# Queries and keys transposed by VectorE and DMA instead of TensorE, in one layer of a hybrid decoder

**Profiler page.** How to read it: one execution, slowest core, us unless ns; L and a number is a source line. 1 busy time by engine, 2 the same in 40 slices (tenths; PEclk the granted TensorE clock), 3 DMA queues, 4 the chain that set the end, 5 groups by cost and what they waited for, 6 DMA issues and landing times.

```text
span 326.8 us, 4308 instructions
## 1 busy us (share of the span) xinstructions
PE 321.4 (98%) x1667; PEld 269.3 (82%) x1667; DVE 226.1 (69%) x326; ACT 183.4 (56%) x260; POOL 20.8 (6%) x33
## 2 busy tenths in 40 slices
PE   8999999999999999999999999999999999999995
PEld 4887888887878889888888888888888888888884
DVE  4788899878975779867565575475655754856863
ACT  3796874589465639644554455355434553635842
POOL 4004440002400000000000000000000000000000
PEclk9999999999999999999999999999999999999999
DMA  7999675594765453576655656656566566560002
GB/s 218 391 296 321 209 223 171 153 359 144 241 207 183 131 193 127 197 222 182 210 188 189 189 173 212 189 185 197 189 192 194 190 194 191 177 203 9 0 34 96
DMA packets 27688, 61.83 MB, mean 189 GB/s; under 512 B 2266, under 2 KB 4372, under 8 KB 27668
## 3 DMA queue, kind: packets, MB, share of 16 engines
q1 hardware_dynamic: 27648, 61.56, 58.0%
q10 hardware_dynamic: 20, 0.01, 0.0%
HBM read 59.19 MB, written 2.36 MB: 188 GB/s over the span
## 4 chain that ended last, share of the span: by engine, by line
PE 95%; DVE 4%; ACT 0%; issue 0%
PE ps L1352 18%; PE ps L1078 17%; PE ps L1079 17%; PE ps L1082 17%; PE ps L1355 9%; PE ps L1102 3%; PE ps L1109 2%; DVE w_lo L633 1%; PE ps L1417 1%; PE ps L1418 1%; PE ps L1416 1%; PE ps L1130 1%; PE ps L1125 1%; PE ps L1372 1%; PE ps L1113 1%; PE ps L1228 1%
## 5 line engine op out<-in xcount | busy, mean ns | idle before, releaser
L966 DVE TENSOR_TENSOR w_lo<-w_raw,w_hi 128x1024 fp32r<-128x1024 f32 x56 | 68.5, 1225 | 55.9 <-ACT w_hi L587 55.8
L587 ACT ACTIVATE w_hi<-w_raw 128x1024 fp32r<-128x1024 f32 x56 | 59.3, 1060 | 74.3 <-PE ps L1355 40.2
L1352 PE MATMUL ps<-act_hl,w_hi 128*128 128x512 f32 x248 | 77.9, 396 | 0.0
L633 DVE TENSOR_TENSOR w_lo<-w_raw,w_hi 128x1024 fp32r<-128x1024 f32 x48 | 59.8, 1260 | 17.0 <-ACT w_hi L371 16.8
L371 ACT ACTIVATE w_hi<-w_raw 128x1024 fp32r<-128x1024 f32 x48 | 50.4, 1058 | 29.8 <-PE ps L1082 29.8
L1078 PE MATMUL ps<-w_hi,mix_hi 128*128 128x512 f32 x160 | 62.6, 391 | 0.0
L1079 PE MATMUL ps<-w_lo,mix_hi 128*128 128x512 f32 x160 | 62.4, 390 | 0.0
L1355 PEld LDWEIGHTS ps<-act_hl,w_lo 128*128 128x128 f32 x248 | 46.6, 188 | 10.9
L1082 PE MATMUL ps<-w_hi,mix_lo 128*128 128x512 f32 x160 | 50.0, 390 | 0.0
L1355 PE MATMUL ps<-act_hl,w_lo 128*128 128x256 f32 x248 | 48.8, 278 | 0.0
L1078 PE MATMUL ps<-w_hi,act_hl 128*128 128x512 f32 x96 | 38.7, 403 | 0.0
(11 more groups left out here) (230 smaller groups left out, 333.0 us busy)
## 6 DMA issues: line engine op xcount, KB each, us to landing
w_raw<-in_w_up SPq DMA_DIRECT2D x32, 512.0 KB, 4.3
w_raw<-in_w_down SPq DMA_DIRECT2D x32, 512.0 KB, 4.3
w_raw<-in_w_in SPq DMA_DIRECT2D x20, 512.0 KB, 5.4
w_raw<-in_w_out SPq DMA_DIRECT2D x8, 512.0 KB, 6.7
w_raw<-in_w_ple_gate SPq DMA_DIRECT2D x8, 512.0 KB, 4.4
w_raw<-in_w_in SPq DMA_DIRECT2D x4, 528.0 KB, 8.5
h<-in_x SPq DMA_DIRECT2D x2, 512.0 KB, 7.2
probs_via<-z SPq DMA_DIRECT2D x4, 192.0 KB, 3.3
```

The costliest lines, as they stand in the source:

```text
L587: nc.scalar.activation(halfmat(w_hi, v, 2), raw_half(v), ACT.Copy).then_inc(hi_done, 1)
L633: nc.vector.tensor_tensor(halfmat(w_lo, v, 2), raw_half(v), halfmat(w_hi, v, 2).bitcast(F32), ALU.subtract).then_inc(lo_done, 1)
L966: nc.vector.tensor_tensor(halfmat(w_lo, v, 2), raw_half(v), halfmat(w_hi, v, 2).bitcast(F32), ALU.subtract).then_inc(lo_done, 1)
L1352: nc.tensor.matmul(ps[:, bank + nt, :], wh[:, k, u], act_hl[:, 2 * j + k, :, :], start=j == 0 and k == 0, stop=False, skip_group_check=True)
```

**Old kernel.**

| what | value |
|---|---|
| time, median of 3 runs (lowest, highest) | 330.55 us (329.47, 331.37) |
| time of the profiled execution | 328.54 us |
| its span | 326.8 us |
| TensorE (PE) busy | 321.4 us, 98% |
| VectorE (DVE) busy | 226.1 us, 69% |
| ScalarE (ACT) busy | 183.4 us, 56% |
| GpSimd (POOL) busy | 20.8 us, 6% |
| granted TensorE clock, share of full speed | 0.999 |
| DMA traffic | 61.83 MB |

**Computes.**

```python
u = rms_norm(h, g_mix); z = u @ w_in
gq, gk, gv, gg, ga, mq, mk, mv = jnp.split(z, split_points, axis=-1)
log_a = jax.nn.log_sigmoid(ga @ w_gla_a2 + b_gla_a) / GLA_TAU
o_gla = gla_chunked(heads(gq), heads(gk), heads(gv), heads(log_a))
o_gla = rms_norm(o_gla, g_gla_out) * jax.nn.silu(gg)
q = rope(rms_norm(heads(mq), g_moba_q), positions)
k = rope(rms_norm(heads(mk), g_moba_k), positions)
o_moba = moba_attention(q, k, heads(mv))       # causal softmax, 4 heads of 128
h = h + jnp.concatenate([o_gla, o_moba], axis=-1) @ w_out
h = h + jnp.square(jax.nn.relu(rms_norm(h, g_ffn) @ w_up)) @ w_down
h = h + jax.nn.sigmoid(rms_norm(h, g_ple_gate) @ w_ple_gate) * rms_norm(p @ w_ple_proj, g_ple_emb)
```

**Patch.** Rotated queries and keys are transposed as squares by VectorE, written to DRAM and read back by DMAs on the queue of the weights; ScalarE then copies the landed queries side by side, and the scores read the landed keys with a stride. The scores stand behind halves 17 and 18 (before: 15 and 16), and the GLA products behind half 19 (before: behind 17, with 18 and 19 after them). VectorE's half 16 goes ahead of the GLA operands, the refinement of the queries' factor behind half 17, and the transpose of the softmax weights behind the states. Means for the queries, keys and the GLA output are taken in ScalarE's logarithm (its scale and bias), and VectorE takes them again where its refinement needs them. One more warm-up matmul is added.

```diff
-WARM_UP = (6, 2)
+WARM_UP = (6, 3)
-GLA_TURN, PROBS_TURN = 22, 30
+Q_TURN, K_TURN, GLA_TURN, PROBS_TURN = 17, 21, 23, 30
...
-        k_T = qk_T[:, HEADS * SEQ:].rearrange("p (h s) -> p h s", h=HEADS)
+        k_landed = qk_T[:, HEADS * SEQ:]
+        k_T = k_landed.rearrange("p (i h t f) -> p h t i f", i=4, h=HEADS, t=T)
...
 # DMA queue
+                    if v == Q_TURN:
+                        sp.wait_ge(q_squared, 1)
+                        turn_out(q_squares, q_via, q_out)
+                    if v == Q_TURN + 1:
+                        sp.wait_ge(q_out, 16 * 4)
+                        nc.sync.dma_start(q_landed, q_via.rearrange("j q i x -> (j q) (i x)")).then_inc(q_in, 16)
+                    if v == K_TURN:
+                        sp.wait_ge(k_squared, 1)
+                        turn_out(k_squares, k_via, k_out)
+                        sp.wait_ge(k_out, 16 * 4)
+                        nc.sync.dma_start(k_landed, k_via.rearrange("j q i x -> (j q) (i x)")).then_inc(k_in, 16)
...
 # ScalarE
+                if width:
+                    link(nc.scalar.activation(dst, src, ACT.Ln, scale=1.0 / width, bias=eps[:, 0:1]))
...
             split(12)
-            act.wait_ge(qkT_done, 1)
-            nc.scalar.activation(q_T.rearrange("p (a h) s -> p a (h s)", a=2), ps[:, 4:6, :], ACT.Copy).then_inc(qkT_copied, 1)
...
             group_out(2)
+            act.wait_ge(q_in, 16)
+            nc.scalar.activation(q_T.rearrange("p h (t i f) -> p (h t) i f", t=T, i=4),
+                                 q_landed.rearrange("p (i b f) -> p b i f", i=4, b=8), ACT.Copy).then_inc(q_side_by_side, 1)
             split(16)
-            act.wait_ge(qkT_done, 2)
-            nc.scalar.activation(k_T.rearrange("p (a h) s -> p a (h s)", a=2), ps[:, 6:8, :], ACT.Copy).then_inc(qkT_copied, 1)
...
 # VectorE
             rope_low(0, rope_q)
+            dve.wait_ge(qk_ready, 2)
+            nc.vector.transpose(q_squares.rearrange("p j (h t) f -> p t h j f", t=T),
+                                z[:, Z_MQ, :, :].rearrange("p t (h j f) -> p t h j f", h=HEADS, j=4)).then_inc(q_squared, 1)
...
             split(14)
-            dve.wait_ge(rough_qk, 1)
-            link(refine(rs_q[:, :], ss_q[:, :], nq[:, :]))
-
-            link(nc.vector.tensor_scalar(rs_q[:, :], rs_q[:, :], HD ** -0.5, None, ALU.mult))
+            dve.wait_ge(qk_ready, 6)
+            nc.vector.transpose(k_squares.rearrange("p j (h t) f -> p t h j f", t=T),
+                                z[:, Z_MK, :, :].rearrange("p t (h j f) -> p t h j f", h=HEADS, j=4)).then_inc(k_squared, 1)
             split(15)
+            split(16)
...
-            split(16)
             split(17)
+            link(nc.vector.tensor_scalar(ss_q[:, :], ss_q[:, :], 1.0 / HD, EPS, ALU.mult, ALU.add))
+            dve.wait_ge(rough_qk, 1)
+            link(refine(rs_q[:, :], ss_q[:, :], nq[:, :]))
...
             split(22)
-            dve.wait_ge(probs_ready, 2)
-            nc.vector.transpose(probs_squares.rearrange("p j b f -> p b j f"),
-                                probs.rearrange("p h (m j f) -> p (h m) j f", m=3, j=4)).then_inc(probs_squared, 1)
...
             last.then_inc(states_ready, 1)
+            dve.wait_ge(probs_ready, 2)
+            nc.vector.transpose(probs_squares.rearrange("p j b f -> p b j f"),
+                                probs.rearrange("p h (m j f) -> p (h m) j f", m=3, j=4)).then_inc(probs_squared, 1)
             split(23)
...
 # TensorE
-            head_transposes(0, 4)
-            for v in (10, 11, 12):
-                w_in_half(v)
-            w_in_half(13)
-            pe.wait_ge(qk_ready, 6)
-            head_transposes(1, 6)
-            w_in_half(14)
-            w_in_half(15)
...
+            for v in (10, 11, 12, 13, 14, 15):
+                w_in_half(v)
...
-            pe.wait_ge(qkT_copied, 2)
+            w_in_half(16)
+            w_in_half(17)
...
+            pe.wait_ge(q_side_by_side, 1)
+            pe.wait_ge(k_in, 16)
             scores(0)
             scores(1)
-            w_in_half(16)
+            w_in_half(18)
             scores(2)
             scores(3)
-            w_in_half(17)
+            w_in_half(19)
...
-            w_in_half(18)
-            w_in_half(19)
-
             pe.wait_ge(z_ready, 4)
```

More of the change, by code:

```diff
@@ L167, in build @@
         rs_o = sb("rs_o", [P, 8])
+        ms_o = sb("ms_o", [P, 8])
         one = sb("one", [P, 1])
+        eps = sb("eps", [P, 1])
         zeros = sb("zeros", [P, NW], BF16)
@@ L192, in build @@
         probs_T = work[:, :].rearrange("p (i b f) -> p i b f", i=4, b=3 * HEADS)
+        q_squares = z[:, Z_GG, :, :].rearrange("p t n -> p (t n)").rearrange("p (j b f) -> p j b f", j=4, b=8)
+        q_landed = z[:, Z_GV, :, :].rearrange("p t n -> p (t n)")
+        k_squares = gla_T[:, :, :].rearrange("p b s -> p (b s)").rearrange("p (j b f) -> p j b f", j=4, b=8)
+        k_via = nc.dram_tensor("k_via", (4, SQ, 4, 8 * SQ), F32, kind="Internal").ap()
+        q_via = nc.dram_tensor("q_via", (4, SQ, 4, 8 * SQ), F32, kind="Internal").ap()
         gla_via = nc.dram_tensor("gla_via", (4, SQ, 4, 8 * SQ), F32, kind="Internal").ap()
@@ L238, in build @@
         sq_ready, msq_ready, rough_qk, qk_ready = sem("sq_ready"), sem("msq_ready"), sem("rough_qk"), sem("qk_ready")
-        qkT_done, qkT_copied = sem("qkT_done"), sem("qkT_copied")
+        q_squared, q_out, q_in, q_side_by_side = sem("q_squared"), sem("q_out"), sem("q_in"), sem("q_side_by_side")
+        k_squared, k_out, k_in = sem("k_squared"), sem("k_out"), sem("k_in")
         gla_ops, gla_squared, gla_out, gla_in, gla_side_by_side = (
@@ L379, in link, with rough_rsqrt @@
                 act.wait_ge(act_chain, links[0])
-            def rough_rsqrt(dst, src, s):
-                link(nc.scalar.activation(dst, src, ACT.Ln))
+            def rough_rsqrt(dst, src, s, width=None):
+                if width:
+                    link(nc.scalar.activation(dst, src, ACT.Ln, scale=1.0 / width, bias=eps[:, 0:1]))
+                else:
+                    link(nc.scalar.activation(dst, src, ACT.Ln))
                 nc.scalar.activation(dst, dst, ACT.Exp, scale=-0.5).then_inc(s, 1)
@@ L453, in _ @@
             act.wait_ge(neg_abs_ready, 1)
-            act.wait_ge(ones_ready, 1)
+            act.wait_ge(ones_ready, 2)
             link(nc.scalar.activation(la_nabs[:, :, :], la_nabs[:, :, :], ACT.Exp))
@@ L472, in _ @@
             act.wait_ge(msq_ready, 1)
-            rough_rsqrt(rs_q[:, :], ss_q[:, :], rough_qk)
+            rough_rsqrt(rs_q[:, :], ss_q[:, :], rough_qk, HD)
             group_out(1)
@@ L478, in _ @@
             split(12)
-            act.wait_ge(qkT_done, 1)
-            nc.scalar.activation(q_T.rearrange("p (a h) s -> p a (h s)", a=2), ps[:, 4:6, :], ACT.Copy).then_inc(qkT_copied, 1)
             split(13)
             act.wait_ge(msq_ready, 2)
-            rough_rsqrt(rs_k[:, :], ss_k[:, :], rough_qk)
+            rough_rsqrt(rs_k[:, :], ss_k[:, :], rough_qk, HD)
             split(14)
@@ L529, in _ @@
             nc.scalar.activation(e[:, :, 0:NW], e_first, ACT.Copy).then_inc(pp_copied, 1)
-            act.wait_ge(o_ms, 1)
-            rough_rsqrt(rs_o[:, :], ss_o[:, :], o_rough)
+            act.wait_ge(o_ms, 2)
+            rough_rsqrt(rs_o[:, :], ss_o[:, :], o_rough, DV)
             split(26)
@@ L646, in _ @@
             nc.vector.memset(zeros[:, :], 0.0).then_inc(zeros_ready, 1)
+            nc.vector.memset(eps[:, :], EPS).then_inc(ones_ready, 1)
             nc.vector.memset(one[:, :], 1.0).then_inc(ones_ready, 1)
@@ L735, in mean_square @@
                 dve.wait_ge(sq_ready, i + 1)
-                link(nc.vector.tensor_reduce(ssd[:, :].rearrange("p (h t) -> p t h", h=HEADS),
-                                             squares.rearrange("p (t h d) -> p t h d", t=T, h=HEADS), AXIS_X, ALU.add))
-                mean_eps(ssd[:, :], ssd[:, :], HD, msq_ready)
+                nc.vector.tensor_reduce(ssd[:, :].rearrange("p (h t) -> p t h", h=HEADS),
+                                        squares.rearrange("p (t h d) -> p t h d", t=T, h=HEADS), AXIS_X, ALU.add).then_inc(msq_ready, 1)
             def rope_low(i, tab):
@@ L766, in _ @@
             dve.wait_ge(rough_qk, 2)
+            link(nc.vector.tensor_scalar(ss_k[:, :], ss_k[:, :], 1.0 / HD, EPS, ALU.mult, ALU.add))
             link(refine(rs_k[:, :], ss_k[:, :], nq[:, :]))
@@ L788, in _ @@
                                     src.rearrange("p t (a j f) -> p t a j f", a=2, j=4)).then_inc(gla_squared, 1)
-            split(16)
             split(17)
+            link(nc.vector.tensor_scalar(ss_q[:, :], ss_q[:, :], 1.0 / HD, EPS, ALU.mult, ALU.add))
+            dve.wait_ge(rough_qk, 1)
+            link(refine(rs_q[:, :], ss_q[:, :], nq[:, :]))
+            link(nc.vector.tensor_scalar(rs_q[:, :], rs_q[:, :], HD ** -0.5, None, ALU.mult))
             split(18)
@@ L875, in _ @@
                                                AXIS_X, ALU.add)
-                link(last)
```

(29 more changed lines are left out.)

**After the run.** The kernel now needs 1.1% more time.

The changed kernel takes 333.41 us (median of 4, 332.88 to 335.83) against 330.06 us of the kernel before (median of 4, 329.47 to 331.37). The ratio, taken over all the runs and not from the two medians, is 1.011, 95% interval 1.0075 to 1.0146: about 3.4 us slower. The profiled execution of after took 333.09 us with a span of 331.4 us, that of before 328.54 and 326.8. The profiled execution of before lies 1.5 us under its median, so the two spans differ by 4.6 us where the medians differ by 3.4.

The account below looks back on a forecast made before the run. The prediction took TensorE to bound the stage: 1.7 us saved on head transposes, about 1.5 us given back waiting for VectorE, near nothing in sum. Predicted 330.3 us, range 328.4 to 332.4.

Parts of the forecast that it names:

- ScalarE's copy of group 4 ends at 78.3 to 78.6 us, so the state products stay nearly in place: Before the state products: the copy ended at 78.40 us before the change and was expected at 78.3 to 78.6.
- The sum: TensorE arrives about 1.7 us earlier at the gated output's transposes and waits there: -1.7 + 1.5 us, near nothing.
- the strongest way to the slower side: Gated part's round trip queues behind the keys' and two weight loads; state products start a microsecond late, VectorE adds its transpose: 332.3 us.
- The head transposes cost TensorE 1.7 us: Sixteen head transposes leave TensorE in two batches of eight, about 0.8 us each plus a slowed first product: 1.7 us.
- VectorE gives the 1.7 us back, as a wait of TensorE ahead of the transposes of the gated output: VectorE, full from 80.95 us, makes TensorE wait there for all or most of the 1.7 us; 1.5 us in the sum.
- 92 to 93.2 us: Predicted end of the VectorE chain, at the normalised output, which ended at 92.28 us before the change.
- The place of the softmax's transpose: VectorE's 1.77 us transpose moves behind the states from before them, where 0.84 us was idle, and lengthens its chain.
- The warm-up matmul costs nothing: At the kernel's start: the extra warm-up matmul falls into a wait of TensorE and costs nothing.

**Why the prediction was wrong.**

I forecast 330.3 us, no change, with a range up to 332.4; it is 333.4, slower by 1.1%.

**The main cause.** The write-out of the GLA operands, the first half of their round trip through DRAM, was issued right behind the keys' read-back and two weight loads of 0.5 MB. Its four DMAs landed in 5.9 us instead of 2.3, ScalarE got the operands at 72.3 us and finished the copy of group 4 (the values that the GLA's state products read) at 82.8, and TensorE waited 3.9 us for it and then worked at 1.2 GHz for a while, 1.6 us more. With the round trip moved ahead of the two loads, and nothing else, the kernel took 329.43 us instead of 333.41, no different from the kernel before (ratio 1.0002, 0.9983 to 1.0021). With one load left ahead it took 330.85. The Trainium skill, in "DMA: Bandwidth & Descriptors", section "Queues, rings and completion order", says that each DMA engine consumes a queue's descriptors in the order of its ring. The landing times of 2.8, 3.6 and 5.9 us with none, one and two loads ahead agree. No run issued the write-out on another queue, so how much of the delay is the order in the queue and how much the sharing of the DMA engines is not shown.

**The step that failed: ScalarE's copy of group 4 ends at 78.3 to 78.6 us, so the state products stay nearly in place.** The copy ended at 82.8, and the state products started at 82.84 instead of 79.81. The sum had no term for the GLA operands' round trip, which amounts to taking its old length; before the change the write-outs landed in 2.3 us and ScalarE had the operands before it needed them. Only the strongest way to the slower side named the two loads in the queue, and it sized them at one microsecond and 332.3 us in all. It was 3.9 us of waiting, and the sum had no term at all for the clock, 1.6 us.

**The head transposes cost TensorE 1.7 us: right.** The first scores started at 62.00 us before and at 66.49 after. Two more halves stand ahead of them now (24 products of 0.227 us, 5.45 us), and the first weight product itself started 0.87 us later (10.19 and 11.06). 62.00 + 5.45 + 0.87 - 66.49 is 1.8 us.

**VectorE gives the 1.7 us back, as a wait of TensorE ahead of the transposes of the gated output: not in the changed kernel, and right in kind once the queue is mended.** In the changed kernel TensorE and VectorE came late there together, and TensorE's weight load waited 0.4 us (0.5 before). With the round trip moved ahead of the loads, TensorE waits 0.9 us ahead of the state products and 1.4 us ahead of the gated output's transposes. From the first weight product to those transposes it took 82.72 us (11.03 to 93.75) against 82.23 before (10.19 to 92.42): 1.8 us saved and 2.3 us of waiting. The median of 329.43 us against 329.67 shows neither a gain nor a loss. VectorE's chain ended with the normalised output at 93.7 us there and at 96.9 in the changed kernel; I had said 92 to 93.2 for the changed kernel. The place of the softmax's transpose, to which I gave the weight, changes little: with it back ahead of the states as well the kernel took 329.53 us, and with it back alone, the two loads still ahead, 333.10. What holds VectorE up in that chain is in part something else: three subtractions for the low halves of the weights stand in it and took 5.05 us before and 4.72 with the round trip moved, the longest of them 2.30 and 2.29 us, where 1.22 is the usual. The longest overlaps GpSimd's multiplications by the gain of the GLA output (81.89 to 85.41 us before); that these slow VectorE is not shown, as no run moves them.

**The warm-up matmul costs nothing: right by the profiles, not tested alone.** The embedding's first product starts 0.77 to 0.78 us after ScalarE starts to round its weights, in the profile of before and in all five with the third warm-up. In the changed kernel the three warm-ups ended at 5.74 us and TensorE then waited 0.77 us. The first weight product came 0.3 to 0.9 us later than in the profile of before in all five. The input's two loads landed in 7.2 us before and in 7.1 to 8.3 us in these, and in four of the five ScalarE waited 0.3 to 0.6 us for the embedding's weights to land. Whether the change or the spread between executions makes this stays open.

The account of the profiled spans: -1.8 (transposes) + 0.9 (start) + 3.9 (wait) + 1.6 (clock) is 4.6 us, the difference of 326.8 and 331.4. The medians differ by 3.4 us; the profiled execution of before was 1.5 us under its median, and which term that shortens is not shown.

**What to carry to other kernels.**

When a round trip through DRAM shares a queue with prefetches, price it by what is issued in the microseconds ahead of it, not by how long it took when the queue was empty; a wait in that queue for one round trip lets the prefetches pile up right in front of the next. Put the transfer that an engine is waiting for first: with the two loads issued behind it, at 66.1 us instead of 60.4, no engine waited for them. And work taken from an engine that never pauses came back as waits here, because the engine that took it over had little idle time left in the chain that the first one waits for.

**What the hardware showed that was not expected.**

- A long wait was charged twice: behind 3.9 us without a matmul the granted clock fell to 0.51 to 0.57 of full speed and came back about 3.7 us later, 1.6 us lost. Behind waits of 0.9 and 1.4 us in the other kernels it stayed at 1.00.
- Loads ahead of a write-out did not add up evenly: the first 0.5 MB moved the read-back by 0.7 us, the second by 2.7 us. Between 63 and 65 us the DMA engines moved 345 GB/s with one load ahead and 198 GB/s with two.
- One VectorE subtraction of 128x1024 values took 2.30 us in the kernel before, where 1.22 is the usual; GpSimd multiplied during the first half of it. That the one slows the other is not tested.
